# A new order for the first projection, and the end of the first expert layer regrouped, in a one-core fused transformer kernel

## The chip, the cores and the metric

The kernel runs on one NeuronCore of a Trainium2 chip. The metric is the device time of one execution in microseconds; the figure of a kernel is the median of several executions. A matrix engine (PE), a vector engine (DVE), a scalar engine (ACT), GpSimd (POOL) and the queue engine SP each run their own list of instructions in program order and meet through semaphores. Transfers are issued from SP, ACT and POOL and are carried by the core's 16 DMA engines.

## The reference

Two blocks in a row on a sequence of 256 latent tokens and 256 context tokens, width 1024. The first block has two layers of mixer and sixteen-expert MLP, each mixer and each MLP behind an RMS norm whose shift and scale come from a conditioning vector:

```python
mod = jax.nn.silu(c) @ ada_w[layer] + ada_b[layer]          # 6 * 1024 columns: sh1, sc1, g1, sh2, sc2, g2
xm = modulate(rmsnorm(h, norm_g[layer, 0]), sh1, sc1)        # x * (1 + scale) + shift; the same for the context
y, yc = fnet_na_mixer(xm, cm, w_in, w_out, rpb, need_ctx)    # layer 0: 2560-column projection, FFT, local attention
y, yc = retention_mixer(xm, cm, w_in, w_out, decay, ...)     # layer 1: 6144-column projection, retention
h = h + g1 * y
f = moe_ffn(tok, router_w, router_b, w1, w3, w2)             # top 2 of 16 experts, gates from the router
h = h + g2 * f
```

The second block (attention in three dilations beside a gated recurrence) follows and is not touched by the change.

## The kernel before

**Weights.** All weights lie in one array of blocks of 128 x 4096 floats (2 MB). SP streams them in order through a ring of three slots: block n goes to slot n % 3 and is issued once slot's former block was released (`w_free`). A block of conditioning weights is released by the first matmul of `mod_cols_of`, a block of projection weights by `release` when PE has used all four quarters. The order at the start is four blocks of conditioning weights (n = 0 to 3), then five blocks of `mixab_w_in` (n = 4 to 8, `B_MIX`).

**Products in three terms.** Operands are split into a rounded high part (ACT) and the rest (DVE), and `three_terms` multiplies high by high, low by high and high by low. A projection unit is 128 output columns by 512 tokens: 8 slices k, three matmuls of 512 columns each, accumulated in one PSUM bank. For quarter p of a block ACT writes `mix_hi(p)` (`dw_hi`) and DVE the low part (`dw_lo`). For slice k of the activations ACT writes `mix_x` (two instructions, `nm_x`) and DVE the same value and its low part `XT_lo` (three instructions, `nm_lo`).

**The beginning.** PE multiplies the first block of conditioning weights (`mod_rows_of`, 16 matmul pieces; ACT copies the result out in `rows_out`; PE turns it in `mod_cols_of`; DVE adds the bias in `mods_out`), sums the squares of the input (`norm_sum`), does the other three blocks, and DVE forms `gains` and raises `mod_ready`. Only then are the activations scaled. Units 0 to 3 use PSUM banks 0 to 3; unit u >= 4 waits for `mx_ev` >= u - 3, ACT's copy of unit u - 4 out of its bank.

**The small transfers on ACT's queue.** Between the splits and the first of those copies ACT issues 16 transfers that spread the attention bias table `rpb` into SBUF, 768 runs of 256 bytes each:

```python
for r in range(ROWS):
    for kr in range(ROWS):
        act.dma_start(bias_na[...], bass.AP(tensor=rpb.tensor, ..., ap=[[1, GRID_W], [RPB_HEAD, NA_H], [1, GRID_W]]))
for u in range(22):
    act.wait_ge(mx_mm, u + 1)
    nc.scalar.activation(dst, ps[:, u % 4, ...], ACT.Copy, ...).then_inc(mx_ev, 1)
```

**The end of the experts of layer 0.** The routed experts write their rows to DRAM (`y_d`); after the last one POOL issues eight gathers (two for each of four token tiles), which DVE combines with the gates in place (L2115, L2116). PE turns the tiles back (L912) and DVE adds them to the residual `hT` (L2123), ACT squares it, PE sums the squares (`norm_after`). Three blocks of conditioning weights of layer 1 (numbers 13 to 15, `late_mods`) stand between the last expert and this: on PE ahead of the turning, on DVE ahead of combining. Then ACT takes the root (`norm_root`, L1434), DVE the reciprocal (L1918), and the retention projection starts with the latent half: per slice DVE scales (L2295), ACT writes `ret_x`, DVE writes the same in full (L2281) and the low part (L2283).

Of the kernel before, what the change touches and what calls it, by code (L numbers as in the profile page):

```python
# [22 lines left out]
P = 128  # L23
D = 1024
# [29 lines left out]
ADA_CUTS = (0, 4, 8, 13, 16, 24)  # L54
ADA_BLOCKS = [range(a, b) for a, b in zip(ADA_CUTS, ADA_CUTS[1:])]
B_ADA0 = 0
B_MIX = B_ADA0 + 4
B_ADA1 = B_MIX + 5
# [112 lines left out]
def build(nc, w_all, h0, smalls, rpb, cst_d, ca_d, cb_d, cc_d, sel_d, toep_d, xtok_d, y_d, out_d):  # L171
    ctx = ExitStack()
    with ctx:
# [70 lines left out]
        def block_of(a):  # L244

            cut = max(c for c in ADA_CUTS if c <= a)
            return dict(zip(ADA_CUTS, (B_ADA0, B_ADA1, B_ADA2, B_ADA3, B_ADA4)))[cut] + a - cut

# [180 lines left out]
        def mix_part(p, of):  # L429

            n = B_MIX + p // 4
# [161 lines left out]
        def _(pool):  # L593
# [25 lines left out]
            pool.wait_ge(mod_ready, 1)  # L619
# [24 lines left out]
        def _(pe):  # L644
# [66 lines left out]
            def norm_part(i):  # L711

                a, b = NORM_COLS[i]
                pe.wait_ge(nm_part, (i + 1) // 2)
                nc.tensor.matmul(ps[:, 7, 0:b - a], ones, squares_of(i)[:, 0], start=True, stop=False)
                norm_sum(i, KT - 1)
# [6 lines left out]
            def late_mods(bank):  # L723
# [3 lines left out]
                mod_cols_of(13, bank)  # L727
                mod_rows_of(15, 2)
                mod_cols_of(14, bank)
                mod_cols_of(15, bank)  # L730
# [69 lines left out]
            def routed(layer):  # L800
# [103 lines left out]
                if layer == 0:  # L904
                    late_mods(4)
# [15 lines left out]
            def dense(layer):  # L921
# [5 lines left out]
                if layer == 0:  # L927
                    late_mods(6)
# [48 lines left out]
            mod_rows_of(0, 0)  # L977
            pe.wait_ge(ld_cst, 16)
            for k in range(KT):
                norm_sum(0, k)  # L980
            for a in range(1, 4):
                mod_rows_of(a, a % 2)
                mod_cols_of(a - 1, 2)
            mod_cols_of(3, 2)
            unit = 0
            for b in range(5):
                for m in range((4, 4, 4, 2, 0)[b]):
                    if unit >= 4:
                        pe.wait_ge(mx_ev, unit - 3)
                    pe.wait_ge(dw_lo, unit + 1)  # L990
                    w, w2 = mix_hi(unit), mix_part(unit, ring_r)
                    for k in range(KT):
                        if unit == 0:
                            pe.wait_ge(nm_lo, k + 1)
# [16 lines left out]
                release(B_MIX + b)  # L1011
# [399 lines left out]
        def _(act):  # L1411
# [25 lines left out]
            def norm_hi(i, k, seg, n, to):  # L1437

                act.wait_ge(mod_ready, i + 1)
                act.wait_ge(nm_tmp, NORM_AT[i] + n + 1)  # L1440
                nc.scalar.activation(to[:, k], XT[:, k, seg * SEQ:(seg + 1) * SEQ], ACT.Identity,
                                     scale=gains[:, i, k, seg:seg + 1],
                                     bias=modc[:, i // 2, 24 * (i % 2) + k, seg:seg + 1]).then_inc(nm_x, 1)

            def norm_out(i):

                a, b = NORM_COLS[i]
                act.wait_ge(mod_ready, i + 1)
# [34 lines left out]
            def routed(layer):  # L1483
# [67 lines left out]
                for m in range(KT):  # L1551
                    act.wait_ge(*((f_cT, (KT - 1) * layer + m + 1) if m < KT - 1 else (res_done, 2 * layer + 2)))
                    norm_square(2 * layer + 2, m)

            def dense(layer):
# [15 lines left out]
                for k in range(KT):  # L1571
                    norm_square(2 * layer + 2, k)

# [18 lines left out]
            def mix_split(p):  # L1592

                n = B_MIX + p // 4
# [5 lines left out]

            act.wait_ge(ld_h, 16)
# [3 lines left out]
            for a in range(4):  # L1605
                rows_out(a, a % 2)
            mix_split(0)
            act.wait_ge(mod_ready, 1)
            for k in range(KT):
                act.wait_ge(nm_tmp, k + 1)  # L1610
# [5 lines left out]
            for p in range(1, 5):  # L1616
                mix_split(p)
# [86 lines left out]
            norm_root(2)  # L1704
# [11 lines left out]
            for k in range(KT):  # L1716
                norm_hi(2, k, 1, k, ret_x[1])
# [59 lines left out]
            norm_root(4)  # L1777
            act.wait_ge(nm_ms, 6)
            nc.scalar.activation(inv_rms[:, LAT], ps[:, 6, 0:SEQ], ACT.Sqrt, bias=eps_col, scale=1.0 / D).then_inc(nm_std, 1)
# [109 lines left out]
        def _(dve):  # L1889
# [8 lines left out]
            def mods_out(a, bank, at=0):  # L1898

                dve.wait_ge(mt_mm, 12 if a == 10 else a + 1)  # L1900
                layer, m = a // 12, 4 * (a % 12)
# [3 lines left out]
                if a % 6 == 3:  # L1905
# [8 lines left out]
            def norm(i):  # L1914
                a, b = NORM_COLS[i]
                r = inv_rms[:, 0:b - a]
                dve.wait_ge(nm_std, i + 1)
                link(nc.vector.reciprocal(r, r))  # L1918
                if i in (2, 4):
                    return  # L1920
                for n, k in enumerate(ROUTER_K[i // 2] if i else range(KT)):
# [6 lines left out]
                    if i == 1 and n == 3:  # L1928
                        mods_out(8, 6)
                        mods_out(9, 6)  # L1930
                        dve.wait_ge(mod_ready, 2)
# [19 lines left out]
            def late_mods(bank):  # L1951

                for a in range(13, 16):
                    mods_out(a, bank)
# [47 lines left out]
            def routed(layer):  # L2002
# [685 lines left out]
```

## Time and profile before

| | us |
|---|---|
| median of 3 runs | 1913.17 |
| lowest and highest | 1910.34, 1913.34 |
| the profiled execution's own time | 1912.51 |
| its span from first to last instruction | 1910.7 |
| PE busy | 1741.8 (91% of the span) |
| DVE busy | 1123.2 (59%) |
| ACT busy | 983.4 (51%) |
| mean granted clock of PE | 0.946 of full speed |

All times in the rows are microseconds from the start of the span. A name behind an engine, such as L693, is a line of the kernel before; L693 is the matmul in `three_terms`, L673 the one in `mod_rows_of`, L684 that in `mod_cols_of`, L700 that in `norm_sum`. "ACTq" and "SPq" are the issuing of transfers by these engines. What an engine waited for stands in brackets behind its row.

### The profile page before, as it was taken

What the parts mean: (1) busy time and instruction counts of PE and PEld (TensorE: products, weight loads), DVE (VectorE), ACT (ScalarE), POOL (GpSimd) and SP (SyncE); (2) the same over time, 40 slices, a digit from 0 to 9 for tenths busy, and PEclk for the clock granted to TensorE, in tenths of its full rate; (3) what the DMA queues carried; (4) which work ended last, traced back from release to release, by engine and by line L of the source; (5) the groups of instructions that cost most, each with busy time, mean ns of one, the idle gap of its engine ahead of it and who ended that gap; (6) DMA issues with size and microseconds to landing.
All of it is one profiled execution on the core that took longest, in us unless ns stands there. A gap on an engine that the chain in (4) does not pass through costs nothing.

```text
span 1910.7 us, 27380 instructions
## 1 busy us (share of the span) xinstructions
PE 1741.8 (91%) x11008; PEld 1445.7 (76%) x11008; DVE 1123.2 (59%) x1499; ACT 983.4 (51%) x1286; POOL 71.3 (4%) x68
## 2 busy tenths in 40 slices
PE   5999989699999869999878879999959989999898
PEld 2786665588888648889656668888848988887588
DVE  2440664799989574343231278988955584634464
ACT  3322663488888544224321268888844572344352
POOL 0000000100000100000000010000010000100100
PEclk8999999799999969999989979999979998999899
DMA  8726004799999853224344469999964444264521
GB/s 333 159 88 240 26 1 187 292 398 406 409 403 402 342 228 132 88 88 144 122 176 176 154 229 411 406 408 403 401 247 147 184 149 161 60 201 159 132 67 67
DMA packets 52979, 421.73 MB, mean 221 GB/s; under 512 B 17028, under 2 KB 18180, under 8 KB 30608
## 3 DMA queue, kind: packets, MB, share of 16 engines
q1 hardware_dynamic: 26272, 364.55, 48.8%
q0 software_dynamic: 8592, 32.69, 5.5%
q10 hardware_dynamic: 18016, 23.07, 3.8%
q8 instruction: 75, 1.23, 0.3%
q14 instruction: 24, 0.20, 0.0%
HBM read 399.27 MB, written 21.02 MB: 220 GB/s over the span
## 4 chain that ended last, share of the span: by engine, by line
PE 82%; DVE 9%; ACT 4%; DMA 3%; issue 2%; POOL 0%; DVEq 0%; SPq 0%; ACTq 0%; POOLq 0%
PE ps L693 43%; PE ps L828 18%; PE ps L650 6%; PE ps L673 2%; PE ps L839 1%; PE ps L684 1%; PE ps L700 1%; DMA arena<-xtok_d,slot_tok 1%; DMA ring<-w_all 1%; PE ps L1226 1%; PE ps L846 1%; PE ps L1071 1%; PE ps L1042 1%; DMA hT<-h 1%; PE ps L1057 1%
## 5 line engine op out<-in xcount | busy, mean ns | idle before, releaser
L2067 DVE TENSOR_TENSOR w_lo<-ring,w_hi 128x1024 fp32r<-128x1024 f32 x384 | 452.7, 1220 | 58.9 <-ACT w_hi L1508 57.2
L1508 ACT ACTIVATE w_hi<-ring 128x1024 fp32r<-128x1024 f32 x384 | 396.4, 1057 | 101.9 <-PE ps L828 60.3
L693 PE MATMUL ps<-XT_lo,arena_r 128*128 128x256 f32 (+1 forms) x1712 | 387.3, 301 | 9.9 <-DVE ring_r L1937 7.2
L693 PEld LDWEIGHTS ps<-XT_lo,arena_r 128*128 128x128 f32 x1712 | 283.3, 191 | 25.7 <-issue 7.9
L828 PE MATMUL ps<-w_hi,x_hi 128*128 128x256 f32 (+1 forms) x768 | 250.1, 326 | 4.9 <-issue 4.8
L828 PE MATMUL ps<-w_lo,x_hi 128*128 128x256 f32 (+1 forms) x768 | 245.8, 320 | 0.0
L828 PE MATMUL ps<-w_hi,x_lo 128*128 128x256 f32 (+1 forms) x768 | 245.8, 320 | 0.0
L693 PE MATMUL ps<-arena_r 128*128 128x512 f32 (+1 forms) x624 | 226.4, 363 | 13.6 <-DVE ring_r L2289 7.5
L1937 DVE TENSOR_TENSOR ring_r<-ring,arena_r 128x1024 fp32r<-128x1024 f32 x96 | 113.7, 1223 | 123.2 <-ACT arena_r L1419 123.0
L693 PE MATMUL ps<-XT_lo,ring_r 128*128 128x256 f32 x640 | 180.5, 282 | 0.0
L828 PEld LDWEIGHTS ps<-w_hi,x_hi 128*128 128x128 f32 x768 | 146.9, 191 | 21.6 <-issue 6.2
L693 PE MATMUL ps<-w_hi,arena_r 128*128 128x512 f32 x512 | 160.7, 395 | 0.0
L828 PEld LDWEIGHTS ps<-w_hi,x_lo 128*128 128x128 f32 x768 | 147.2, 192 | 10.6
L828 PEld LDWEIGHTS ps<-w_lo,x_hi 128*128 128x128 f32 x768 | 146.9, 191 | 10.3
L693 PE MATMUL ps<-arena_r,ring_r 128*128 128x512 f32 (+1 forms) x432 | 151.2, 350 | 0.0
L693 PEld LDWEIGHTS ps<-arena_r 128*128 128x128 f32 x624 | 119.9, 192 | 37.8 <-DVE ring_r L2289 8.7
L693 PE MATMUL ps<-arena_r,XT_lo 128*128 128x512 f32 (+1 forms) x352 | 125.2, 393 | 1.3 <-DVE XT_lo L2385 1.3
L2289 DVE TENSOR_TENSOR ring_r<-ring,arena_r 128x1024 fp32r<-128x1024 f32 x48 | 58.7, 1225 | 115.1 <-ACT arena_r L1713 114.9
L693 PEld LDWEIGHTS ps<-XT_lo,ring_r 128*128 128x128 f32 x640 | 121.6, 190 | 0.0
L1419 ACT ACTIVATE arena_r<-ring 128x1024 fp32r<-128x1024 f32 x96 | 96.7, 1054 | 22.6 <-PE ps L693 20.1
L693 PEld LDWEIGHTS ps<-w_hi,arena_r 128*128 128x128 f32 x512 | 93.8, 188 | 17.9
L693 PE MATMUL ps<-w_lo,arena_r 128*128 128x512 f32 x256 | 99.8, 390 | 0.0
(334 smaller groups left out, 2573.1 us busy)
## 6 DMA issues: line engine op xcount, KB each, us to landing
ring<-w_all SPq DMA_DIRECT2D x172, 2048.0 KB, 9.1
y_d<-arena ACTq DMA_DIRECT2D x32, 512.0 KB, 10.1
arena<-toep_d POOLq DMA_DIRECT2D x16, 384.0 KB, 10.3
arena<-rpb ACTq DMA_DIRECT2D x16, 192.0 KB, 6.1
xtok_d<-arena ACTq DMA_DIRECT2D x6, 512.0 KB, 2.7
hT<-h SPq DMA_DIRECT2D x1, 2048.0 KB, 12.9
arena<-cb_d POOLq DMA_DIRECT2D x1, 1536.0 KB, 8.8
arena<-cc_d POOLq DMA_DIRECT2D x1, 959.0 KB, 5.4
```

The lines of the kernel that those rows point to most:

```text
L650: last = nc.tensor.matmul(out, a, b, start=(i == 0), stop=(i == len(pairs) - 1))
L673: last = nc.tensor.matmul(ps[32 * j:32 * j + 32, bank, :], c2s[:, 2 * k:2 * k + 32], w[:, k], start=(k < 4), stop=(k >= 4))
L684: last = nc.tensor.matmul(ps[:, bank, at + 2 * c:at + 2 * c + 2], rows_of(a)[:, c // 2, c % 2 * P:(c % 2 + 1) * P], cst[:, CST["fold"]][:, ...
L693: last = nc.tensor.matmul(out, a, b, start=(first and i == 0), stop=(final and i == 2))
L700: last = nc.tensor.matmul(ps[:, bank, 0:b - a], weight, squares_of(i)[:, k], start=(k == first), stop=(k == KT - 1))
L828: last = nc.tensor.matmul(to, x[:, j, k], w[:, q, i * cols:(i + 1) * cols], start=(first and i == 0 and m == 0), stop=(final and i == len( ...
L839: last = nc.tensor.transpose(ps[:, k // 4, (k % 4) * P:(k % 4 + 1) * P], xg[:, j, k * P:(k + 1) * P], ident)
L1419: nc.scalar.activation(z_hi(p), z_part(p, ring), ACT.Copy).then_inc(dw_hi, 1)
L1508: nc.scalar.activation(w_hi[:, q], slot(b, "p (q c) -> p q c", q=4)[:, q], ACT.Copy).then_inc(hi_rdy, 1)
L1937: nc.vector.tensor_tensor(z_part(p, ring_r), z_part(p, ring), as_f32(z_hi(p)), ALU.subtract).then_inc(dw_lo, 1)
L2067: nc.vector.tensor_tensor(w_lo[:, q], slot(base + n, "p (q c) -> p q c", q=4)[:, q], as_f32(w_hi[:, q]), ALU.subtract).then_inc(*split_sig ...
L2289: nc.vector.tensor_tensor(part_of(n, p % 4, p // 4 in RET_V, ring_r), part_of(n, p % 4, p // 4 in RET_V, ring), as_f32(ret_hi(p)), ALU.sub ...
```

## The change

Five things are done.

1. The blocks at the start come in the order conditioning 0, 2, 1 (`MOD_ORDER`), first block of the projection, conditioning 3, other blocks of the projection. The gains of slices 0 to 3 are formed from the first two (`mod_ready` 1), those of slices 4 to 7 from the other two (`mod_ready` 2).
2. The sum of squares at the start is partly added on DVE (`norm_partial`), so that PE does two of its matmuls instead of eight.
3. PE does units 0 to 3 together, slice by slice, and puts conditioning block 3 between their slices. The first block of the projection is therefore released when all four are done; it lies in slot 0, and the third (n = 6) comes into the same slot.
4. After the experts of layer 0 `late_mods` goes behind the residual on DVE and into three PSUM banks; PE keeps it ahead of the turning but waits for ACT's last copy of expert rows first. The roots are taken inside the branch of the experts.
5. At the start of the retention projection the reciprocal covers the latent half only, that of the context half comes after `ret_split(1)`; for odd slices ACT writes the full value too and DVE leaves it out.

```diff
-ADA_CUTS = (0, 4, 8, 13, 16, 24)
+ADA_CUTS = (0, 3, 4, 8, 13, 16, 24)
+MIX_AT = (B_MIX0, *range(B_MIX1, B_MIX1 + 4))
+MOD_ORDER = (0, 2, 1, 3)
...
-            pool.wait_ge(mod_ready, 1)
+            pool.wait_ge(mod_ready, 2)
             pool.dma_start(ca, ca_d).then_inc(ld_ca, 16)
...
                 if layer == 0:
-                    late_mods(4)
+                    pe.wait_ge(f_ya, EXPERTS)
+                    late_mods((4, 5, 6))
...
-            mod_rows_of(0, 0)
+            mod_rows_of(0, 4)
             pe.wait_ge(ld_cst, 16)
+            mod_cols_of(0, 6)
+            norm_part(0)
+            for a in (1, 2):
+                mod_rows_of(a, 4 + a % 2)
+                mod_cols_of(a, (2, 6)[a - 1], after=a)
             for k in range(KT):
-                norm_sum(0, k)
-            for a in range(1, 4):
-                mod_rows_of(a, a % 2)
-                mod_cols_of(a - 1, 2)
-            mod_cols_of(3, 2)
-            unit = 0
-            for b in range(5):
+                pe.wait_ge(nm_lo, k + 1)
+                for unit in range(4):
+                    if k == 0:
+                        pe.wait_ge(dw_lo, unit + 1)
+                    last = three_terms(ps[:, unit, :], mix_hi(unit)[:, k], mix_part(unit, ring_r)[:, k], mix_x[:, k], XT_lo[:, k],
+                                       k == 0, k == KT - 1)
+                    if k == KT - 1:
+                        last.then_inc(mx_mm, 1)
+                if k == 1:
+                    mod_rows_of(3, 5)
+                if k == 2:
+                    mod_cols_of(3, 7, after=3)
+            release(MIX_AT[0])
+            unit = 4
+            for b in range(1, 5):
...
+            def norm_roots(layer):
+
+                norm_root(2 * layer + 2)
+                if layer == 1:
+                    act.wait_ge(nm_ms, 6)
+                    nc.scalar.activation(inv_rms[:, LAT], ps[:, 6, 0:SEQ], ACT.Sqrt, bias=eps_col, scale=1.0 / D).then_inc(nm_std, 1)
...
             for k in range(KT):
+                act.wait_ge(mod_ready, 1 + k // 4)
                 act.wait_ge(nm_tmp, k + 1)
...
-            for p in range(1, 5):
-                mix_split(p)
+                if 1 <= k < 4:
+                    mix_split(k - 1)
+                if k == 3:
+                    mix_split(3)
+                    rows_out(3, 5)
+            mix_split(4)
             for r in range(ROWS):
                 for kr in range(ROWS):
                     act.dma_start(bias_na[(r % 2) * GRID_W:(r % 2 + 1) * GRID_W, r // 2, :, kr * GRID_W:(kr + 1) * GRID_W],
...
-                    late_mods(4)
...
+                if layer == 0:
+                    late_mods()
                 steps.append(steps[0])
...
             for k in range(KT):
+                if k == 4:
+                    mix_split(3)
+                    for late in range(4, KT):
+                        scaled(late)
+                    mods_out(2, 6, 8)
+                    mods_out(3, 7, 16)
+                dve.wait_ge(mod_ready, 1 + k // 4)
                 dve.wait_ge(nm_x, k + 1)
...
-                link(nc.vector.tensor_scalar(part, part, gains[:, i, k, seg:seg + 1],
-                                             modc[:, i // 2, 24 * (i % 2) + k, seg:seg + 1], ALU.mult, ALU.add))
+                if not scaled:
+                    link(nc.vector.tensor_scalar(part, part, gains[:, i, k, seg:seg + 1],
+                                                 modc[:, i // 2, 24 * (i % 2) + k, seg:seg + 1], ALU.mult, ALU.add))
...
             ret_split(1)
+            link(nc.vector.reciprocal(inv_rms[:, CTX], inv_rms[:, CTX]))
             for k in range(KT):
```

**ACT's list around the small transfers.** Before, all scalings of the activations (L1613) wait for the same early signal; the last of them, the splits (L1599), the 16 transfers and the first copies out of PSUM (L1634) stand so:

```order
L1613 ACTIVATE arena_r<-XT,modc,gains 128x256 [waits nm_tmp]
L1613 ACTIVATE arena_r<-XT,modc,gains 128x256
L1599 ACTIVATE arena_r<-ring 128x1024 x3
L1599 ACTIVATE arena_r<-ring 128x1024 [waits w_full2]
L1620 DMA arena<-rpb 64x12x64 x16
L1634 ACTIVATE arena<-ps 128x512 [waits mx_mm]
L1599 ACTIVATE arena_r<-ring 128x1024 [waits mx_mm]
```

After, the same place (lines moved by some 30; L1641 the scaling, L1626 the splits, L1617 `rows_out`, L1666 the copies):

```order
L1626 ACTIVATE arena_r<-ring 128x1024 x2
L1617 ACTIVATE arena<-ps 128x512 [waits mt_mm,mr_mm]
L1641 ACTIVATE arena_r<-XT,modc,gains 128x256 [waits nm_tmp,mod_ready]
L1641 ACTIVATE arena_r<-XT,modc,gains 128x256
...
L1626 ACTIVATE arena_r<-ring 128x1024 [waits w_full2]
L1652 DMA arena<-rpb 64x12x64 x16
L1666 ACTIVATE arena<-ps 128x512 [waits mx_mm]
L1626 ACTIVATE arena_r<-ring 128x1024 [waits mx_mm]
```

The transfers keep their place ahead of the first copy; what moved is what stands ahead of them: the copy of conditioning block 3 and scalings that wait for it.

**PE's list, slices 0 to 2.** After, as PE reaches conditioning block 3 (L697 is the matmul of `three_terms`, L677 that of `mod_rows_of`, L688 that of `mod_cols_of`):

```order
L697 MATMUL ps<-arena_r 128x512 [waits nm_lo]
L697 MATMUL ps<-arena_r,ring_r 128x512
L697 MATMUL ps<-XT_lo,arena_r 128x512
...
L677 MATMUL ps<-ring,c2s 32x512 [waits mr_ev,w_full1]
L677 MATMUL ps<-ring,c2s 32x512 x7
L697 MATMUL ps<-arena_r 128x512 [waits nm_lo]
...
L688 MATMUL ps<-cst,arena 128x2 [waits mt_ev,mr_ev]
L688 MATMUL ps<-cst,arena 128x2 x3
```

Before, all of the conditioning stood ahead of the first product; now its last block is between slices 1 and 3 of the four units.

**DVE's list at the end of the experts of layer 0.** Before:

```order
L1902 TENSOR_TENSOR modc<-ps,sm 128x8 [waits mt_mm] x4
L1909 SCALAR_TENSOR_TENSOR gains<-modc,sm 128x16 [waits mt_ev]
L2115 TENSOR_SCALAR arena<-arena 128x1024 [waits c_ld0]
L2116 SCALAR_TENSOR_TENSOR arena<-arena 128x1024 [waits dve_step]
```

After (L1930 is `mods_out`, L2152 and L2153 the combining, L2160 the residual, L1945 the gains):

```order
L1930 TENSOR_TENSOR modc<-ps,sm 128x8 [waits mt_mm]
L2152 TENSOR_SCALAR arena<-arena 128x1024 [waits c_ld0]
L2153 SCALAR_TENSOR_TENSOR arena<-arena 128x1024 [waits dve_step]
...
L2160 SCALAR_TENSOR_TENSOR hT<-ps,modc,hT 128x256 [waits f_c]
L2160 SCALAR_TENSOR_TENSOR hT<-ps,modc,hT 128x256
L1930 TENSOR_TENSOR modc<-ps,sm 128x8 [waits mt_mm] x3
L1945 SCALAR_TENSOR_TENSOR gains<-modc,sm 128x16 [waits mt_ev]
```

Combining now waits for the gathers alone, and three of the four `mods_out` went behind the residual.

## Rows read from the trace of the kernel before

**Rows 1.** The page's chain that ended last, by engine

```profile
PE 82%; DVE 9%; ACT 4%; DMA 3%; issue 2%; POOL 0%; DVEq 0%; SPq 0%; ACTq 0%; POOLq 0%
```

**Rows 2.** The chain in order of time, 0 to 97 us: start, us, what

```profile
25.51 3.37 DVE inv_rms L1918
...
43.67 0.17 DVE gains L1909
...
57.65 16.91 PE ps L693 x72
...
74.66 22.39 PE ps L693 x96
```

**Rows 3.** Timeline of ACT, 40 to 130 us: start, us, what, idle before

```profile
43.88 4.55 ACT L1613 ACTIVATE arena_r<-XT,modc,gains 128x256 fp32r<-128x256 f32 x9 [0.58 <-DVE gains L1909]
47.97 0.73 ACTq L1620 DMA_DIRECT2D arena<-rpb  x1
...
49.46 3.40 ACTq L1620 DMA_DIRECT2D arena<-rpb  x1
...
52.89 3.69 ACTq L1620 DMA_DIRECT2D arena<-rpb  x1
...
56.60 13.32 ACTq L1620 DMA_DIRECT2D arena<-rpb  x12
69.97 0.60 ACT L1634 ACTIVATE arena<-ps 128x512 f32<-128x512 f32 x1 [14.29 <-PE ps L693]
```

**Rows 4.** Timeline of PE and DVE, 0 to 110 us

```profile
24.61 1.93 PE L673 MATMUL ps<-ring,c2s 128*32 128x512 f32 x16
...
35.80 3.64 PE L673 MATMUL ps<-ring,c2s 128*32 128x512 f32 x16
...
46.14 0.69 DVE L2208 TENSOR_TENSOR XT_lo<-XT,arena_r 128x512 fp32r<-128x512 f32 x1
46.74 0.73 DVE L2205 TENSOR_SCALAR XT<-XT,gains,modc 128x256 f32<-128x256 f32 x2
```

**Rows 5.** Windows: stretch, us, PE, PEld, DVE, ACT, POOL busy, clock, DMA share, GB/s

```profile
33.00:50.50 17.50, 12.57 (x48) 8.39 (x49) 8.01 (x23) 8.28 (x16) 0.69 (x1) 0.51 0.89 346
...
500.00:600.00 100.00, 100.00 (x605) 88.78 (x604) 91.12 (x98) 84.12 (x95) 7.82 (x6) 1.00 0.99 405
```

**Rows 6.** DMA queues, 664.2 to 666.4 us: packets, MB, share of 16 engines

```profile
q1 hardware_dynamic: 43, 0.57, 61.0%
q0 software_dynamic: 65, 0.27, 29.4%
```

**Rows 7.** DMA queues, 56.5 to 70 us

```profile
q10 hardware_dynamic: 8448, 2.12, 111.6%
```

**Rows 8.** DMA issues, 74 to 82 us: size, time from issue to landing

```profile
ring<-w_all SPq DMA_DIRECT2D x1, 2048.0 KB, 7.6
```

**Rows 9.** The chain in order of time, 600 to 760 us

```profile
658.83 8.44 DMA ring<-w_all
...
675.36 0.68 DVE arena L2115
...
683.36 0.49 PE ps L912
...
697.51 3.37 DVE inv_rms L1918
```

**Rows 10.** The chain in order of time, 1370 to 1480 us

```profile
1415.23 7.67 DMA arena<-y_d,tok_row
```

**Rows 11.** Timelines of 655 to 668, 668 to 725 and 1415 to 1450 us

```profile
668.25 0.94 POOL L611 DMA_INDIRECT arena<-y_d,tok_row  x1 [0.30 <-issue]
...
695.50 1.28 ACT L1434 ACT_TABLE_LOAD   x1
...
710.74 0.41 DVE L2281 TENSOR_SCALAR XT<-XT,gains,modc 128x256 f32<-128x256 f32 x1
...
712.66 2.77 DVE L2302 TENSOR_TENSOR XT<-hT,inv_rms 128x256 f32<-128x256 f32 x8
...
715.34 2.36 DVE L2289 TENSOR_TENSOR ring_r<-ring,arena_r 128x1024 fp32r<-128x1024 f32 x2
...
1434.31 1.75 DVE L1918 RECIPROCAL inv_rms<-inv_rms 128x256 f32<-128x256 f32 x1 [2.27 <-ACT inv_rms L1434]
```

More of the change, by code:

```diff
@@ L1553, in routed @@
                     norm_square(2 * layer + 2, m)
+                norm_roots(layer)
             def dense(layer):
@@ L1572, in dense @@
                     norm_square(2 * layer + 2, k)
+                norm_roots(layer)
             def experts(layer):
@@ L1599, in mix_split @@
                 nc.scalar.activation(mix_hi(p), mix_part(p, ring), ACT.Copy).then_inc(dw_hi, 1)
+            rows_out(0, 4)
+            table(ACT.Sqrt)
             act.wait_ge(ld_h, 16)
@@ L1604, in _ @@
             norm_root(0)
[L1605 to L1608, printed above, removed]
+            rows_out(1, 5)
+            rows_out(2, 4)
             for k in range(KT):
+                act.wait_ge(mod_ready, 1 + k // 4)
                 act.wait_ge(nm_tmp, k + 1)
@@ L1904, in mods_out @@
                                         ALU.add).then_inc(mt_ev, 1)
-                if a % 6 == 3:
+                if a in (1, 3):
+                    dve.wait_ge(mt_ev, a + 1)
+                    half_k = slice(m - 8, m - 4)
+                    nc.vector.scalar_tensor_tensor(
+                        gains[:, 0, half_k], modc[:, 0, m:m + 4], 1.0,
+                        sm[:, SM["norm_g"]][:, half_k].unsqueeze(2).broadcast_to([P, 4, 2]), ALU.add, ALU.mult
+                    ).then_inc(mod_ready, 1)
+                elif a % 6 == 3:
                     dve.wait_ge(mt_ev, a + 1)
@@ L1949, in norm_partial, with late_mods @@
                     last.then_inc(nm_part, 1)
-            def late_mods(bank):
+            def late_mods():
                 for a in range(13, 16):
-                    mods_out(a, bank)
+                    mods_out(a, a - 9, 8 * (a - 13))
             def rank(src, out, q):
@@ L2137, in dense @@
                 if layer == 0:
-                    late_mods(6)
+                    late_mods()
                 else:
@@ L2185, in _, with scaled @@
             nc.vector.tensor_copy(tok_bf[:, :], cst[:, CST["tok"]])
-            dve.wait_ge(ld_h, 16)
-            norm(0)
-            for a in range(4):
-                mods_out(a, 2)
+            mods_out(0, 6)
+            for m in range(KT):
+                norm_partial(0, m)
+            dve.wait_ge(nm_std, 1)
+            link(nc.vector.reciprocal(inv_rms[:, 0:T], inv_rms[:, 0:T]))
+            dve.wait_ge(ld_h, 16)
+            def scaled(k):
+                nc.vector.tensor_tensor(XT[:, k], hT[:, k], inv_rms[:, 0:T], ALU.mult).then_inc(nm_tmp, 1)
+            for k in range(4):
+                scaled(k)
+            mods_out(1, 2)
             def mix_split(p):
@@ L2643 @@
     blocks.append(expert_blocks(0))
-    blocks.append(ada[3])
+    blocks.append(ada[4])
     rw = a["ret_w_in"][0]
@@ L2649 @@
     blocks.append(weight_blocks(rw[:, 2048:], D, 512))
[L2650 removed]
+    blocks.append(ada[5])
     blocks.append(weight_blocks(a["ret_w_out"][0], 2048, 256))
```

80 lines of the change are left out of this document (41 added, 39 removed).

## The prediction

> **What bounds the kernel now.** I read the chain that ended last first: PE makes 82% of it [rows 1]. What is not PE's is hidden nowhere, so time moved at one of the joints between stages moves the end by the same amount, and PE-bound stages only shift. The change touches two such joints. At the first, the chain runs through the norm and the conditioning until `gains` at 43.67 us, through the slices of the activations, and from 57.65 us PE is continuous: units 1 to 3 until 74.56, unit 4 from 74.66 on [rows 2]. At the second it runs from the last expert through the load of conditioning block 15, combining at 675.36, the first turned tile at 683.36 and the reciprocal at 697.51 [rows 9]. I then read ACT's timeline [rows 3], because PE's unit 4 waits for ACT's copy of unit 0, and the DMA queues under it [rows 6 to 8].
>
> **The first joint: when PE has done units 0 to 3.** The scalings no longer wait for all four conditioning blocks. DVE's six additions of squares (0.69 us each, [rows 4]) end at about 20.7, two norm matmuls at the half clock end near 24.3, nearly where the eight ended, so the reciprocal of 3.37 us [rows 2] ends at 28.5, not at 28.9. Conditioning block 1 is then turned at 29.1 and `mod_ready` 1 stands at 31.4 instead of 43.8. ACT does block 2's copy first and starts slice 0 at 31.7. From there DVE is the slower one: 1.4 us for each slice (0.73 and 0.69, [rows 4]), 1.2 for each low part of a weight quarter. Four slices and four quarters keep it until 43.0, so PE has all four units' slice 0 by 44.3. It works at the half clock there, as in [rows 5] (0.51), until about 47. Slice 1 ends at 48.4, conditioning block 3 takes 1.93 [rows 4], slice 2 takes 2.8 (12 of the 0.233 us matmuls of [rows 2], 22.39 / 96), and its turning ends at about 54.2. `mod_ready` 2 stands at 54.6. Five more steps of 2.8 us (slices 3 to 7) bring PE to 68.2, against 74.56: 6.4 us earlier. DVE's 1.4 us a slice hides under PE's 2.8.
>
> **The wait that comes instead.** Unit 4 needs ACT's copy of unit 0, and ACT's list has the 16 small transfers ahead of it. Before they began at 47.97, 4.1 us after `gains` was ready, and the last was issued at 69.92 (56.60 + 13.32); the copy starts at 69.97, after 14.29 us without work on ACT itself, and unit 0 had been done since about 57.5 [rows 3]. PE came to need it at 74.66, so the cover was 4 us. Now they stand behind scalings that wait for `mod_ready` 2. Only nine instructions are between, so I let them begin at 55.6 (bounds 54.8 and 56.2), 7.6 later, while PE needs the copy 6.4 earlier. Their length undisturbed: two short ones, then 1.11 each (13.32 / 12), 17.0 in all; before it was 21.95, because two issues hung for 3.40 and 3.69 us while a weight block was still arriving [rows 3]. So the last issue ends between 72.6 and 77.6; I take 75.3, the load of `ca`, which POOL now issues at the same moment, being in the way for a part.
>
> At 68.2 PE releases the first projection block, and SP issues two weight loads at once, n = 6 and n = 7, since n = 7 had been waiting behind it with its slot free. They begin to move at about 69.7 and at 405 GB/s [rows 5] 4.19 MB keep the 16 engines busy for 10.3 us (alone, one takes 7.6 with its latency, [rows 8]). How much of the engines do the small transfers get beside them? The nearest rows are the gathers beside a weight load: 65 packets against 43 in 2.2 us [rows 6], which is turn by turn, packet for packet, the small ones a little ahead. Alone, the small transfers move 8448 packets in 13.5 us [rows 7], 626 a us; beside a weight load, at one for each 16 KB packet, about 25 a us. They all but stand still from 69.7 to 80.0, and the 5.6 us that were left at 69.7, less 0.4, come after it: last issue at 85.3, copy at 85.9, unit 4 at 86.2. That is 11.5 us after 74.66. Bounds from 72.6 and 77.6: 83.2 and 88.5, so +8.5 and +13.8.
>
> The Trainium skill ("DMA: Bandwidth & Descriptors", "Queues, rings and completion order") says that an engine changes between queues after a whole packet of some 9 to 17 descriptors. If what the trace counts are descriptors, the small transfers would get a third of the engines instead of a twenty-fifth, and the last issue would come near 83.5, 2 us earlier. [Rows 6] speak for turns of one, and no row here shows 256-byte runs beside a weight load for long.
>
> PE then stands for 18 us and resumes at the half clock, which it does not do at this point now. The same 16 matmuls take 3.64 at the half clock and 1.93 at the full one [rows 4]; with some 3.4 to 6.8 us before the clock is back (slices began at 47 and the clock rose at 50.5, [rows 5] ends there), half of it is lost: +2.3, bounds 1.6 and 3.1. First joint: **+13.8**, bounds +10 and +17.
>
> **The second joint.** Combining no longer waits for `mods_out` at 675. It waits for its gathers: the last is issued at 668.25 [rows 11] and, with the 7.67 us of layer 1's last one [rows 10], lands at 675.9; the first three tiles are combined by then. The fourth takes 2.0 (0.68 and 1.30), so the turned tile comes at 678.0, not 683.36 [rows 9]: **-5.3**. PE's `late_mods` is done at 674.6 and hidden. The extra wait for the last copy of expert rows costs PE 1.2 us ahead of a load that it awaits anyway: nothing. DVE's moved `mods_out`, four of 0.17, lie under PE's last sums and the root. The table load ahead of the root (1.28, [rows 11]) goes, but PE's sum ends with it: -0.1. The reciprocal falls from 3.37 to 1.75 [rows 11]: **-1.6**. Four slices lose an instruction of 0.34 net (0.41 alone, [rows 11]), but the last odd one now waits for ACT's second write: **-0.9**. Against it, the reciprocal of the context half now stands ahead of the eight scalings (2.77) and the third and fourth quarter (2.36) [rows 11]. Before, that third quarter was ready 3.8 us after the second, 0.7 before PE got to it; now 5.6 after: **+1.4**. Sum -6.5, bounds -4 (the gathers a little later, the clock worse) and -9. In layer 1 the roots move as well, without a reciprocal; I take nothing, bounds minus and plus 1.28, a table load.
>
> **Sum.** +13.8 - 6.5 = +7.3, on the profiled execution's own 1912.51: 1919.8. That execution lies 0.66 under the median of the runs, so I say **1920.0**. Its own range is 1914 to 1926.
>
> **Rivals.**
> - *The small transfers are not held up by the weight loads* (chance 0.15). For it: the gathers got some of the engines in [rows 6]. Against it: per packet only, and here a packet is 256 bytes. Unit 4 would start at 76.1; +1.4, +1.6 for the clock, -6.5: -3.5, so 1909.7, within 0.2%.
> - *The first joint does what it says* (chance 0.10): the issues cost ACT less when the engines are free, and the copy of unit 0 comes before PE needs it. It decides as soon as 16 issues take under 12 us, 0.75 each; the shortest row is 0.73 [rows 3], and that is for a queue that was empty. Then -6.4 - 6.5 = -12.9: 1900, faster.
> - *The first joint is later still* (chance 0.13): slices 0 and 1 or the splits take longer than I reckon, for instance because the clock never rises in the broken stretch before 48 us, so that everything from `mod_ready` 2 on is 3 to 6 us later: 1923 to 1926.
> - *The forecast* (chance 0.62), the turns of many descriptors, at 1918, among it.
>
> **How the numbers follow.** What a measurement of this kernel can tell from no change is about 0.2%, 3.8 us. Of the forecast's 0.62, about 0.10 lie under 1917, for a large second joint and a short hold-up; slower: 0.52 + 0.13 = 0.65. Same: 0.10 and 0.08 of the first rival, 0.18. Faster: 0.10 and the first rival's other 0.07, 0.17. The range from 1908 to 1927 leaves out the second rival, the edge of the first and the worst of the third.
>
> **What would show it.** In the changed kernel's profile: PE's first slices of four units near 37 us and units 0 to 3 done near 68; ACT's transfers of `rpb` beginning near 55 to 56, and a few of them of several us each between 70 and 82, beside the two weight loads; PE idle from about 68 to 86, released by ACT's copy out of PSUM, and the clock at one half behind it. At the second joint, combining of the fourth tile near the landing of the last gather, and a reciprocal of 1.75 us on either side of the latent slices. I am wrong if PE's idle time ahead of unit 4 is under 5 us, or if `rpb` is issued in under 14 us.

## The result, and the profile after

The kernels ran alternately, 18 executions of each. Before: median 1910.73 us (1908.92 to 1913.34). After: **1915.64 us** (1911.41 to 1919.33). The ratio is 1.0019, with a 95% interval of 1.0012 to 1.0026: the change costs 3.6 us (2.3 to 5.0), about half of the 7.3 that were forecast. The kernel before is itself 2.4 us below the median of the three runs that were known when the forecast was made. The profiled execution of after has a span of 1914.2 us (own time 1916.07) and a clock of 0.947.

The chain by engine, which answers to [rows 1]; the issuing of transfers by ACT is now in it:

```profile
PE 81%; DVE 8%; ACT 4%; DMA 3%; issue 2%; ACTq 1%; POOL 0%; SPq 0%; DVEq 0%; POOLq 0%
```

The chain in order of time, 0 to 130 us (start, us, what), against [rows 2]:

```profile
25.20 3.37 DVE inv_rms L2229
...
41.64 6.50 PE ps L697 x18
48.14 1.85 PE ps L677 x16
...
54.58 0.71 ACTq L1652
...
70.65 9.71 ACTq L1652
80.39 3.18 ACTq L1652
...
85.30 24.85 PE ps L697 x96
```

The joint is as forecast: one reciprocal as long as before, slices 0 and 1 with block 3 behind them (16 matmuls of L677 in 1.85 us), and then a chain that ends in ACT's list of small transfers. Unit 4 starts at 85.30; in [rows 2] it started at 74.66. One transfer takes 9.71 us to issue and one 3.18. ACT's timeline, for the same stretch, against [rows 3]:

```profile
56.74 2.44 ACTq L1652 DMA_DIRECT2D arena<-rpb  x1
59.21 25.39 ACTq L1652 DMA_DIRECT2D arena<-rpb  x12
84.65 0.60 ACT L1666 ACTIVATE arena<-ps 128x512 f32<-128x512 f32 x1 [25.44 <-issue]
```

Twelve transfers need 25.39 us instead of 13.32. The queues from 72 to 80 us (packets, MB, share of 16 engines), against [rows 6, 7]:

```profile
q1 hardware_dynamic: 209, 3.16, 97.3%
q10 hardware_dynamic: 209, 0.05, 2.9%
```

One small packet moves for each 16 KB packet of the weights: 26 a us, where [rows 7] had 626 a us. What PE's clock does (windows: us, PE, PEld, DVE, ACT, POOL busy, clock, DMA share, GB/s):

```profile
69.50:80.00 10.50, 0.00 (x0) 0.00 (x0) 0.00 (x0) 0.00 (x0) 0.00 (x0) 0.69 1.09 355
85.30:110.00 24.70, 24.70 (x96) 19.71 (x96) 11.15 (x8) 9.82 (x13) 0.00 (x0) 0.89 0.14 16
```

Units 4 to 7 take 24.85 us at 0.89 instead of 22.39 at full clock: part of the stretch is at the lower of the two levels, after 17 us without a matmul. The clock is at 0.50 from 85.3 to 90.5, then at 1.00.

The second joint, the chain from 660 to 760 us, against [rows 9]:

```profile
683.88 8.54 DMA arena<-y_d,tok_row
692.45 0.76 DVE arena L2152
693.24 1.29 DVE arena L2153
694.58 0.49 PE ps L917
...
707.67 1.76 DVE inv_rms L1956
...
719.23 1.14 DVE ring_r L2347
720.37 1.67 DVE inv_rms L2359
722.07 2.77 DVE XT L2361 x8
724.84 1.15 DVE ring_r L2347
726.03 5.92 PE ps L697 x48
```

Combining waits for the last gather and for nothing else; the conditioning is out of the chain. The reciprocal is halved, and its other half, with the scalings, stands between the second and the third quarter.

Where the time stands on the way: each matmul of after against the same matmul before, by its start time in the two traces. Units 0 to 3: -6.7 us. Unit 4: +10.6. At 110 us +13.1, at 650 +15.6, at 760 +8.9, at 1425 +9.5, at 1450 +7.4, at 1650 +6.3, at 1825 +3.5, at the end +3.5. So both joints came out as forecast (+13.1 for +13.8, and -6.7 for -6.5), and 6.0 us were given back behind 1425 us, where the change edits nothing that the chain runs through. The 2.5 us that were lost between 110 and 650 us are scatter: in the second trace of the same kernel (`after_again`, below) this stretch is as long as before, and in `a_only` it is 0.6 longer.

### The profile page after: what moved, and what is told of

It reads as the page before. It is cut to its first block, busy times and chain, and to the rows that moved or that the text cites. A ratio compares the mean times of both kernels' runs of the same rounds, so it can differ in the third digit from the quotient of the medians.

```text
span 1914.2 us, 27383 instructions
## 1 busy us (share of the span) xinstructions
PE 1731.7 (90%) x10996; PEld 1438.8 (75%) x10996; DVE 1126.4 (59%) x1503; ACT 982.5 (51%) x1289; POOL 71.4 (4%) x68
## 4 chain that ended last, share of the span: by engine, by line
PE 81%; DVE 8%; ACT 4%; DMA 3%; issue 2%; ACTq 1%; POOL 0%; SPq 0%; DVEq 0%; POOLq 0%
PE ps L697 42%; PE ps L832 18%; PE ps L654 6%; PE ps L677 2%; PE ps L843 1%; ACTq L1652 1%; PE ps L704 1%; PE ps L688 1%; DMA arena<-xtok_d,slot_tok 1%; DMA arena<-y_d,tok_row 1%; PE ps L850 1%; PE ps L1242 1%; PE ps L1087 1%; PE ps L1058 1%; PE ps L1073 1%
## 5 line engine op out<-in xcount | busy, mean ns | idle before, releaser
L697 PE MATMUL ps<-XT_lo,arena_r 128*128 128x256 f32 (+1 forms) x1712 | 388.1, 301 | 9.9 <-DVE ring_r L1975 7.2
L697 PEld LDWEIGHTS ps<-XT_lo,arena_r 128*128 128x128 f32 x1712 | 284.5, 191 | 26.2 <-issue 8.1
L697 PE MATMUL ps<-arena_r 128*128 128x512 f32 (+1 forms) x624 | 227.4, 364 | 31.6 <-ACT arena L1666 16.9
L697 PE MATMUL ps<-XT_lo,ring_r 128*128 128x256 f32 x640 | 181.5, 284 | 0.0
L697 PEld LDWEIGHTS ps<-arena_r 128*128 128x128 f32 x624 | 120.6, 193 | 55.1 <-ACT arena L1666 17.0
L697 PE MATMUL ps<-w_hi,arena_r 128*128 128x512 f32 x512 | 160.8, 395 | 0.0
L832 PEld LDWEIGHTS ps<-w_hi,x_lo 128*128 128x128 f32 x768 | 147.2, 192 | 10.6
L832 PEld LDWEIGHTS ps<-w_lo,x_hi 128*128 128x128 f32 x768 | 147.1, 191 | 10.5
L697 PE MATMUL ps<-arena_r,ring_r 128*128 128x512 f32 (+1 forms) x432 | 152.3, 353 | 0.0
L697 PE MATMUL ps<-arena_r,XT_lo 128*128 128x512 f32 (+1 forms) x352 | 124.4, 390 | 1.3 <-DVE XT_lo L2444 1.3
L697 PEld LDWEIGHTS ps<-XT_lo,ring_r 128*128 128x128 f32 x640 | 121.5, 190 | 0.0
L697 PEld LDWEIGHTS ps<-w_hi,arena_r 128*128 128x128 f32 x512 | 93.8, 188 | 17.9
L697 PE MATMUL ps<-w_lo,arena_r 128*128 128x512 f32 x256 | 99.8, 390 | 0.0
## 6 DMA issues: line engine op xcount, KB each, us to landing
arena<-toep_d POOLq DMA_DIRECT2D x16, 384.0 KB, 10.5
hT<-h SPq DMA_DIRECT2D x1, 2048.0 KB, 12.9
```

The costliest lines, as they stand in the source:

```text
L697: last = nc.tensor.matmul(out, a, b, start=(first and i == 0), stop=(final and i == 2))
L832: last = nc.tensor.matmul(to, x[:, j, k], w[:, q, i * cols:(i + 1) * cols], start=(first and i == 0 and m == 0), stop=(final and i == len( ...
```

## The experiments

Three questions: is the hold-up of the transfers caused by the weight loads; does each joint keep its size alone; and where do the 6 us behind 1425 come from? The shift of a matmul is always that against the same matmul of the kernel before, unless said otherwise; a shift of the end is that of the trace.

**Each joint alone.** `a_only` is after with the second joint (steps 4 and 5) undone, `b_only` is before with these two steps alone:

```diff
 # b_only against before
-                    late_mods(4)
+                    pe.wait_ge(f_ya, EXPERTS)
+                    late_mods((4, 5, 6))
...
             ret_split(1)
+            link(nc.vector.reciprocal(inv_rms[:, CTX], inv_rms[:, CTX]))
```

> The changed kernel without its second joint (late_mods, the roots and the start of the retention projection as before). Theory 1 (the two joints add up, the rest only shifts): PE's first joint costs +13.1 us up to 110 us as in the changed kernel's trace, unit 4 starts at 85.3, and the whole is 11 to 14 us slower than before (1922 to 1925). Theory 2 (what was lost at the first joint is given back in later stages, since those have other waits): under 9 us slower. If the stages between 330 and 480 us are again 2.5 us longer than before, that length follows from the first joint; if not, it is scatter of the clock.

> The kernel before with the second joint alone changed. Theory 1: 6.5 us faster (1904), PE's third retention block starting 6.7 us earlier, nothing else. Theory 2 (moving the roots into the branch also saves at the end of the second expert layer, where the changed kernel's trace is 2.1 us shorter): 8 to 9 us faster (1902).

`a_only`: 1919.09 against 1911.94, ratio 1.0041 (1.0027 to 1.0054), +7.8 us. `b_only`: 1907.36, ratio 0.9971 (0.9961 to 0.9982), -5.5 us. The second joint is worth what it should be (6.5 was expected, inside the interval of 3.4 to 7.5). The profiled execution of `b_only` is the slowest of its eight, 1910.57, and its trace ends only 1.9 us before the other; its beginning, which no edit touches, is 1.5 us later, and across the joint itself, from 650 to 760 us, it gains 5.2. The first is worth 7.8 us by the clock of the chip, although the trace of `a_only` shows unit 4 at 85.60 and a shift of +13.5 at 110 us: it is +12.9 still at 1425, +11.0 at 1450 and +7.2 at the end. So under 9 us are left, as the second theory had it, and what is given back belongs to the new beginning, not to the second joint.

**The hold-up.** `hold_load` is after, but SP keeps the weight loads n = 6 and n = 7 back until all 16 transfers have landed:

```diff
-            holds = {B_MOE0 + 1: (x_st, 64), ...}
+            holds = {B_MIX1 + 1: (ld_rpb, 256), B_MOE0 + 1: (x_st, 64), ...}
```

> The changed kernel with SP's loads of n = 6 and 7 held until all 16 bias transfers have landed. Theory 1a (the weight loads starve the small transfers): the last issue ends at 72 to 74 instead of 84.6, none longer than 2.5 us, unit 4 starts at 73 to 75, and the whole is 10 to 13 us faster than the changed kernel (1903 to 1906). Theory 1b (the issue that took 9.7 us hangs for a reason of its own, such as the length of ACT's queue): unit 4 still starts after 80.

1906.12 us, ratio 0.9964 (0.9951 to 0.9977), 10.5 us under after's ratio. ACT's timeline of `hold_load`:

```profile
56.68 2.52 ACTq L1652 DMA_DIRECT2D arena<-rpb  x1
59.23 15.07 ACTq L1652 DMA_DIRECT2D arena<-rpb  x12
74.35 0.60 ACT L1666 ACTIVATE arena<-ps 128x512 f32<-128x512 f32 x1 [15.23 <-issue]
```

Without a weight load beside them the twelve take 15.07 us instead of 25.39, none of them longer than the 2.52 shown, and unit 4 starts at 75.0. The loads alone are the hold-up, 10.3 us of it in the trace, which is what two blocks take at 405 GB/s.

**The transfers out of the way.** `rpb_late` issues them in fours behind the copies of units 3 to 6; `rpb_early` issues nine ahead of the copy of conditioning block 3, and the other seven where after has all 16:

```diff
 # rpb_late against after
-            for r in range(ROWS):
-                for kr in range(ROWS):
-                    act.dma_start(bias_na[...], ...)
             for u in range(22):
...
                     mix_split(u + 5)
+                    if 3 <= u < 7:
+                        bias_rows(4 * u - 12, 4 * u - 8)
 # rpb_early against after
+                    bias_rows(0, 9)
                     rows_out(3, 5)
             mix_split(4)
+            bias_rows(9, 16)
```

> The changed kernel with the 16 bias transfers issued in fours behind ACT's copies of units 3 to 6. Theory 1 (PE's 16.9 us of waiting ahead of unit 4 are ACT's issuing): unit 4 starts at 68.6, no wait over 1 us in the projection, and with the clock kept the whole is 17 to 19 us faster than the changed kernel, 12 to 14 faster than before (1897 to 1899). Theory 2 (unit 4 would soon wait for something else, for its weights' low parts or for the load of n = 6): gain under 10 us.

> The changed kernel with nine of the 16 bias transfers issued ahead of ACT's copy of conditioning block 3 and seven at their old place. Theory 1 (ACT's issuing is the only thing in the way, and ACT is idle for 10.8 us there): conditioning is not later by more than 1 us, unit 4 starts at 68 to 69, and the whole is within 2 us of the version with the transfers behind the copies, 0.7 us better if anything (1892 to 1895). Theory 2 (weight loads that are under way at 39 us hold these issues as they hold the later ones): the copy of conditioning block 3 comes over 3 us later and unit 4 after 72.

`rpb_late`: 1893.69 us against 1911.94, ratio 0.9909 (0.9894 to 0.9924). `rpb_early`: 1895.04 against 1911.09, ratio 0.9915 (0.9895 to 0.9935). Unit 4 follows unit 3 without a gap in both. `rpb_late` gained 21 us on after where 17 to 19 were expected; the step described below, which was not known yet, is in it as well. ACT's timeline of `rpb_early`:

```profile
33.33 5.17 ACTq L1632 DMA_DIRECT2D arena<-rpb  x1
38.53 9.74 ACTq L1632 DMA_DIRECT2D arena<-rpb  x6
...
66.61 0.60 ACT L1671 ACTIVATE arena<-ps 128x512 f32<-128x512 f32 x1 [7.04 <-PE ps L697]
```

The copy of unit 0 now waits for PE and not for the list. The nine early ones still stall ACT, one for 5.17 us, but at a point where it had time: the copy of block 3 is at 50.44 us and delays nothing. In `rpb_late` the hanging is only moved (a set of four takes up to 10 us, beside the next weight load) and hidden: the units are 5.6 us apart, and PE needs the bank of a unit only four units later.

**A cheaper end of the second joint.** `early_recip` is `rpb_early` with the third quarter split ahead of the context reciprocal and the fourth right behind it:

```diff
             ret_split(1)
+            ret_split(2)
             link(nc.vector.reciprocal(inv_rms[:, CTX], inv_rms[:, CTX]))
+            ret_split(3)
             for k in range(KT):
                 nc.vector.tensor_tensor(XT[:, k, CTX], hT[:, k, CTX], inv_rms[:, CTX], ALU.mult).then_inc(nm_tmp, 1)
-            ret_split(2)
-            ret_split(3)
```

> The same, with the low part of the third retention quarter ahead of the reciprocal of the context half and that of the fourth right behind it. Theory 1 (PE's 2.1 us gap before the third unit of the retention projection, at 726.0 in the changed kernel, is the reciprocal and eight scalings ahead of that quarter): the gap goes, 1.3 to 2 us faster than the run without it (1891 to 1893). Rival (the context slices become late for the ninth unit instead): no gain, and a new gap near 744.

1893.2 us, ratio 0.9914 (0.9895 to 0.9934). The chain of `rpb_early`, and then that of `early_recip`, 690 to 730 us:

```profile
699.27 1.68 DVE inv_rms L2364
700.97 2.77 DVE XT L2366 x8
...
704.93 5.94 PE ps L697 x48
```

```profile
698.81 9.96 PE ps L697 x72
```

PE's wait ahead of the third quarter (1.20 us in `rpb_early`) is gone in the trace and the shift behind it better by 1.7 to 2.0; the timed runs can't tell the two kernels apart.

**Is it scatter?** Both kernels were profiled once more, unchanged, to see how far single traces of one kernel differ.

> The kernel before, profiled once more. Open is why the changed kernel is 6.4 us longer at its two joints and only 3.5 us at its end. [...]

> The changed kernel, profiled once more. [...]

`before_again` took 1911.9 us: its trace differs from the first one of before by up to -3.0 us (at 1000 us; -0.9 at 1050), by -0.5 at 1450 and by -0.6 at the end. `after_again` took 1919.19, and its trace ends 3.1 us later than the first one of after, most of it near 1800 us. So a single trace of after carries 3 us of scatter, from stretches that run at the lower clock level in one execution and not in another. But the step of -2 us at 1450 stands in both traces of after and in neither of before.

**The step that remains.** Every kernel with the new beginning had this step, `b_only` had not. Of the new beginning I took the one part that shortens PE's list: step 2, the squares added on DVE. `norm_only` is before with this step alone:

```diff
-            for k in range(KT):
-                norm_sum(0, k)
+            norm_part(0)
...
+            for m in range(KT):
+                norm_partial(0, m)
             norm(0)
```

> The kernel before with step 2 of the change alone: PE does two matmuls of the sum of squares instead of eight, DVE adds the rest. Near 1440 us all three profiles with the old beginning show a pause of 0.9 to 1.2 us on PE ahead of the third matmul of a projection and a stretch at the half clock behind it; none of the seven with the new beginning does, and they are 2 us shorter there, 0.4 and 0.7 near 1600 to 1625. Theory 5 (the place of PE's later instructions in its list decides: the new beginning has fewer PE instructions, so the same code falls elsewhere in the pieces in which it is fetched): this kernel, six matmuls shorter and otherwise old, has no pause there, is 1.8 to 2.2 us shorter at 1440, 3 us at 1650 against the kernel before, and 2 to 4 us faster as a whole, of which 0.4 us comes from the beginning. Rival (the new order of the blocks does it, through the ring or the clock): the pause is there, and the whole is within 1 us of before.

1906.52 against 1911.63 us, ratio 0.9973 (0.9960 to 0.9985), **-5.2 us**, more than the 2 to 4 that were expected, for a step that moves the beginning by 0.4 and the rest, up to 1425 us, by 0.6. The shift is -2.6 at 1450, -3.7 at 1650 and -6.4 at 1825. The chain of before near 1438 us, the start of the second block's first projection:

```profile
1438.02 0.73 PE ps L693 x2
1438.75 0.50 issue
1439.25 12.45 PE ps L693 x46
```

And of `norm_only`:

```profile
1437.43 11.67 PE ps L693 x48
```

Before, PE does two matmuls, waits for nothing that the profile shows, and does the other 46; then the work is continuous. The same 48 take 13.68 us with the pause and 11.67 without: the pause comes with a stretch at the lower clock. The windows of before, and then of `norm_only`:

```profile
1437.00:1451.00 14.00, 12.48 (x46) 9.88 (x47) 12.79 (x21) 11.84 (x18) 0.00 (x0) 0.88 0.01 2
1795.00:1850.00 55.00, 44.17 (x430) 36.66 (x426) 31.93 (x69) 33.82 (x50) 5.96 (x8) 0.91 0.43 94
```

```profile
1437.00:1451.00 14.00, 13.57 (x57) 10.14 (x58) 13.33 (x22) 11.59 (x16) 0.00 (x0) 1.00 0.09 19
1795.00:1850.00 55.00, 46.35 (x459) 40.03 (x460) 33.08 (x72) 34.69 (x51) 5.94 (x8) 0.97 0.35 72
```

Is it the length of PE's list or the shorter sum? `norm_pad` is `norm_only`, and `after_pad` is after, each with six matmuls of two columns, of no use, ahead of the two that are left:

```diff
+            for k in range(1, 7):
+                pe.wait_ge(nm_sq, k + 1)
+                nc.tensor.matmul(ps[:, 4, 0:2], ones, squares_of(0)[:, k, 0:2], start=True, stop=True)
             norm_part(0)
```

> norm_only (the kernel before with its first sum of squares partly added on DVE) gained 5.2 us, and I put that down to where PE's later instructions lie, since PE's list is six matmuls shorter. Here six matmuls of two columns, of no use, stand ahead of the two that are left, while PE waits anyway; the sum itself and DVE's part stay as in norm_only. They cost nothing in the beginning. Position theory: the list is as long as before's, so the gain is gone: ratio to the kernel before 1.000 (0.9985 to 1.0012), and PE has its pause near 1438 us again. Theory that the shorter work itself, or the earlier norm, gains: ratio 0.997 as norm_only, and no pause near 1438. In between (0.998 to 0.9985) would tell neither.

> The changed kernel with the same six useless matmuls of two columns ahead of its norm matmuls, so that all of its later PE instructions stand six places further on; nothing else is different, unit 4 still starts near 85.5. Position theory: what norm_only gained is lost again, so about 5 us more than the changed kernel: ratio to the kernel before 1.0045 (1.003 to 1.0055). Theory that position is worth nothing: 1.0019 as the changed kernel. With the new beginning PE's list is otherwise ordered and cut anew (two more instructions at the first block), so a smaller part, 2 to 3 us, would not refute the first; no move at all would.

`norm_pad`: 1909.98 against 1912.42 us, ratio 0.9991 (0.9978 to 1.0004). `after_pad`: 1918.55, ratio 1.0040 (1.0025 to 1.0054), 4.0 us above after's ratio. The interval of `norm_pad` overlaps that of `norm_only` a little (0.9960 to 0.9985), so one pair of timed runs would not be enough; two pairs and the traces say the same. The chain of `norm_pad`, and then of `after_pad`, at the start of the same projection:

```profile
1437.99 0.74 PE ps L693 x2
1438.73 0.60 issue
1439.33 12.44 PE ps L693 x46
```

```profile
1448.05 0.73 PE ps L697 x2
1448.79 0.46 issue
1449.24 12.46 PE ps L697 x46
```

Six matmuls that do nothing, 1400 us earlier, bring the pause back in both. The trace of `norm_pad` lies within 0.4 us of that of before from 1050 us to the end, but for 0.6 near 1112. `after_pad`, level with after to 0.4 us at 1400, falls behind it by another 2.2 us until 1450, by 3.4 until 1650 and by 6.0 until 1900, the size of what `norm_only` gave. Against before it stands at +10.0 at 1100, 1425, 1450, 1650 and 1825 and +9.9 at 1900: with the pad, the stages behind the joints only shift. The pause is there in all five traces of kernels that have eight matmuls in this place of PE's list (before twice, `b_only`, `norm_pad`, `after_pad`), and in none of the nine that have two. More instructions alone don't bring it: `kept_warm` (next) has two matmuls there and 76 useless ones at 68 us, a longer list than before's, and it has no pause. The second place is two groups of 12 matmuls of the attention near 1800 us, which run at either clock level. The chains of before and then of `norm_only`:

```profile
1799.44 2.96 PE ps L1366 x12
...
1804.32 2.95 PE ps L1366 x12
```

```profile
1795.77 1.59 PE ps L1365 x12
...
1799.28 1.59 PE ps L1365 x12
```

In `norm_pad` they take 2.95 and 2.96 again. They take that long in the same five traces, and 1.59 in seven of the nine others; `after_again` and `hold_load` have 2.96. This place is moved by the position and by scatter too.

**Keeping the clock.** `kept_warm` is after with 76 useless matmuls on PE behind the release of the first projection block, which were to keep PE busy through its wait:

```diff
             release(MIX_AT[0])
+            warm(4, 76)
             unit = 4
```

> The changed kernel with 76 matmuls of no use (128x512 in bf16) behind the release of the first projection block, which keep PE busy through its wait. Theory 1 (the wait costs 16.9 us, and the half clock behind it 2.5 more): unit 4 starts at 85.3 as before, units 4 to 7 take 22.4 us instead of 24.85, and the whole is 2 to 3 us faster than the changed kernel (1912 to 1914). Rival (the longer time of units 4 to 7 has another cause, such as the low parts of their weights): still 24.8 us, no gain.

1910.84 against 1911.63 us, ratio 1.0002 (0.9993 to 1.0012), 3.2 us under after's ratio and just above the upper end of what was expected. Its windows of PE's wait and of units 4 to 7:

```profile
69.00:87.00 18.00, 16.30 (x74) 7.28 (x76) 0.00 (x0) 0.00 (x0) 0.00 (x0) 1.00 1.07 290
87.70:112.00 24.30, 24.30 (x98) 19.40 (x99) 11.57 (x8) 10.06 (x14) 0.00 (x0) 0.93 0.10 16
```

The useless matmuls were too few for this execution. The twelve transfers took 26.98 us here, and PE's timeline shows the hole that was left:

```profile
83.82 1.67 PE L666 MATMUL ps<-cst 128*128 128x512 bf16 x7
87.69 0.50 PE L697 MATMUL ps<-arena_r 128*128 128x512 f32 x1 [2.20 <-ACT arena L1667]
```

Unit 4 starts at 87.69, 2.4 us later than in after, behind 2.2 us without a matmul, and the clock, at 1.00 until unit 4 starts, is at 0.50 from 88.5 to 91.5. So the trace shows 0.8 us of the 2.5 (24.03 for 24.85), and what a clock kept full right up to unit 4 would give was not measured. This profiled execution, 1916.97, is also the slowest of eleven and slower than after's median, so it can't show where the 3.2 us of the timed runs come from; 76 more instructions move PE's list as well. That they are the clock's is therefore not shown.

## Why the prediction was half right

*The first joint.* Each step held: units 0 to 3 done at 68.4 (68.2 forecast), the transfers from 54.58 (55.6), the loads issued by SP at once when the block is released, from 68.43 on, the last issue at 84.6 (85.3), unit 4 at 85.30 (86.2), the clock +2.5 (+2.3), in sum +13.1 (+13.8). For the clock's return the forecast allowed up to 6.8 us, of which its rows show only 3.5; it took 5.2. `hold_load` shows the cause. The rival that the small transfers are not held up is refuted; a unit 4 near its 76.1 came only with the loads held back (75.0). The rule of the Trainium skill that was weighed there ("DMA: Bandwidth & Descriptors", "Queues, rings and completion order": an engine drains a packet of some 9 to 17 descriptors before it changes queues) isn't borne out in what the trace counts: 209 against 209 from 72 to 80 us, the small ones of 256 bytes (0.05 MB), a single row each. If it counts descriptors, turns are of one. The time that the prediction gives by that rule, an issue 2 us earlier, doesn't follow from its own rows: 10.3 us of weights and the 5.6 us of small transfers fill the same engines for 15.9 us in either order, so the last issue would come near 85.5 both ways. Only the counts tell the two apart, not the end.

*The second joint.* -6.7 in the trace (-6.5), -5.5 timed in `b_only`. Its terms: the turned tile -4.4 instead of -5.3, because the last gather took 8.54 us and not 7.67; the root and norm -1.1 (-0.1 forecast), which made up for it; the reciprocal -1.6, the slices -0.9, the late quarter +1.3 (+1.4). These terms come from one pair of traces and are no finer than about 1 us. From 650 to 760 us the eight traces of kernels with this change gain 4.0 to 6.7 us on the first trace of before, and four others without it (`before_again`, `norm_only`, `norm_pad`, `a_only`) 0.1 to 1.2. So the good match of -6.7 with -6.5 is in part luck; -5.5, timed, is the better figure.

*What failed* is the premise of the first part, that "PE-bound stages only shift", and with it the price of step 2: the reciprocal "ends at 28.5, not at 28.9", 0.4 us and nothing further on. Alone that step is worth 5.2 us. Six instructions fewer on PE change where all later ones lie, and with that a pause of 0.5 us in the second block and the clock level of stretches at 1438, near 1620 and 1800 us. The pads show it on both kernels: 3.4 us between `norm_pad` and `norm_only`, 4.0 between `after_pad` and after. With the eight matmuls' places restored (`after_pad`), the whole difference is 7.6 us (4.8 to 10.3), next to the 7.3 that the two joints were forecast to cost; without them 3.6 was measured. The premise fails by scatter too: stages that no edit touches moved by up to 3.0 us between two executions of one kernel. The forecast of the time, 1920.0, is 4.4 us too high, further off than that of the difference, because its base (1912.7, from three runs) lies 2.0 above the median of 18.

*What stays open.* That the position works through the fetching of instructions is argued only: the pause is marked as time in which PE waits for nothing seen, and it moves with the number of instructions ahead. `kept_warm` has 76 instructions more, further on in the list, and no pause; no run put another number than six in this place, so whether a distance in the list decides or the six matmuls in this place is open. Whether the stretch at 1800 us is the third consequence of it, or half scatter, can't be settled from 14 traces, two of which are exceptions.

*The best version* comes from the same findings. With the transfers out of the way the first joint keeps its own gain: `rpb_late` and `early_recip` at 0.991 are some 17 us faster than before, and 20 to 21 faster than the change as it was made. The second rival ("does what it says", 12.9 us faster) described these kernels, less the 4 us of the position, and what kept the change from being so was the order of ACT's list.

## What to carry to other kernels

When an early stage gets faster, look for the list of issues that stands ahead of its first consumer and for the large transfer that the speed-up releases beside it: small rows next to 16 KB rows all but stop, and the issuing engine stops with them. Issue many small transfers where no weight load is moving and where the engine has slack. And take a change in the number of an engine's instructions as a change of its own: a pad of a few useless ones tells a gain of the work from a gain of the position, which here was as large as the rest of the result.

## What was not expected of the hardware

- Six PE matmuls fewer in the first 25 us are worth 3.4 to 5.2 us of 1910, 1400 us later: a pause of 0.46 to 0.81 us ahead of the third matmul of a projection, in five of five traces where the six are there, with 48 matmuls in 13.68 us instead of 11.67 around it, and in none of nine where they aren't. One of the nine has 76 others instead.
- The same 12 matmuls took 2.95 or 1.59 us in different executions of one kernel (after and `after_again`), and single traces of one kernel ended up to 3.1 us apart; a difference of that size is to be read from timed runs.
- The issue of a transfer of 768 rows of 256 bytes holds ACT for 1.1 us in the mean when alone, and for up to 9.71 us (10.34 in `kept_warm`) beside two weight loads, while 26 of its packets move a us instead of 626.
- PE, busy with useless matmuls from 68 to 85.5 us, had the full clock there; then 2.2 us without a matmul, and the real work behind them began at 1.00 and ran at 0.50 from 88.5 to 91.5.
